# The output's products over attention's columns go ahead of the convolution's, whose rows are normalised from the banks

## The diff under test

- The output's weight is loaded in tiles of 256 rows by 512 columns instead of 512 rows by 256 columns, so that a tile belongs to one pair of column blocks (`p`) and one half of the output (`n`).
- The first five of these tiles are split at the heads of the attention tiles instead of after attention.
- Attention's columns are transposed, scaled and split as soon as attention is normalised. TensorE then transposes the convolution's rows, and multiplies attention's columns (`p` of 0 and 1) into the banks of the output's first half; the convolution's columns (`p` of 2 and 3) are added to them later, and the second half follows. Each matmul is 512 columns wide.
- The convolution's rows are normalised straight from their banks, with one root for all rows, gain and bias taken in the same passes as mean and factor; the second factor too has one root for all. SiLU and squares go row tile by row tile, with the last squares on VectorE.
- The low parts of the merge's columns take one pass from the bank instead of two.

Longer runs of removed lines are left out below, as they stand in the listing of the kernel before.

```diff
@@ -330,7 +330,11 @@
 
     def attend_loads(l, name):
         load_chunks(f"qkv {name}", A["w_in_2"][l], *[(c0, CHUNK) for c0 in QKV], *U_CHUNKS)
-        load_chunks(f"w_o {name}", A["w_o_2"][l], *O_CHUNKS)
+        for n in range(2):
+            for p in range(KD // 2):
+                load_split(f"w_o {name}", ("w_o", name, n, p),
+                           A["w_o_2"][l][2 * p * P:(2 * p + 2) * P, n * BANK:(n + 1) * BANK].rearrange("(k p) n -> p k n", p=P), (2, BANK))
 
     def peer_loads(l, name):
         load_chunks(f"pq {name}", A["peer_wq_2"][l], *O_CHUNKS)
...
 
-    def bank_of_row_chunk(j, i):
-        return 2 * i + j if j < 2 else 2 * j + i
+    def bank_of_output(n, i, t):
+        return 4 * n + 2 * i + t
+    def bank_of_merge(i, j):
+        return 2 * i + j if j < 2 else 4 + 2 * i + j - 2
...
+    def fed_beside(name, i, t):
+        return -(-SPLITS * (NT * i + t + 1) // (NT * ATTENDS[name][2]))
...
@@ -1196,6 +1207,41 @@
                               lambda h, j: val_rows[:, j, (h // G4) * DH:(h // G4 + 1) * DH], qk.bufs, beside)
             while convolved[0] < len(DIAGONALS):
                 convolve()
+            def merge_cols(i, pairs):
+                for j in pairs:
+                    bank = bank_of_merge(i, j)
+                    claim(bank, "merge", name, i, j)
+                    for h in range(2):
+                        for t in range(NT):
+                            rows = qk.o_attn[i] if j < 2 else qk.o_conv[i]
+                            c0 = (2 * (j % 2) + h) * P
+                            said = tensor.transpose(psum[bank][:, h * SEQ + t * P:h * SEQ + (t + 1) * P], rows[:, t, c0:c0 + P], ident[:])
+                    said.then_inc(*T.mark(("filled", "merge", name, i, j)))
+            def output(n, i, t, pairs):
+                bank = bank_of_output(n, i, t)
+                if pairs[0] == 0:
+                    claim(bank, "w_o", name, n, i, t)
+                ts = slice(i * SEQ + t * P, i * SEQ + (t + 1) * P)
+                for p in pairs:
+                    tile = ("w_o", name, n, p)
+                    tensor.wait_ge(*after("split", tile))
+                    tensor.wait_ge(*after("cols", name, "merge", i, p))
+                    said = product(psum[bank][:, :], [x for h in range(2) for x in pieces(at(all_cols, slice(None), 2 * p + h, ts),
+                                                                                          at(parts_of(tile), slice(None), h))],
+                                   first=(p == 0), last=(p == KD // 2 - 1))
+                    filled = [("filled", "w_o", name, n, i, t)] if p == KD // 2 - 1 else []
+                    used = [("split_used", tile)] if (i, t) == (full - 1, NT - 1) else []
+                    if filled or used:
+                        said.then_inc(*T.mark(*(filled + used)))
+            tiles_out = [(i, t) for i in range(full) for t in range(NT)]
+            for i in range(full):
+                tensor.wait_ge(*after("merge normed", name, "attn", i))
+                merge_cols(i, (0, 1))
             tensor.wait_ge(*after("conv pool", name))
             tensor.wait_ge(*after("conv", name))
             for c in TENSOR_BLOCKS:
@@ -1207,22 +1253,15 @@
                     for c in range(NC):
                         said = tensor.transpose(psum[bank][:, c * P:(c + 1) * P], qk.y[:, c, i, t * P:(t + 1) * P], ident[:])
                     said.then_inc(*T.mark(("filled", "conv rows", name, i, t)))
+            for i, t in tiles_out:
+                output(0, i, t, (0, 1))
             for i in range(full):
-                tensor.wait_ge(*after("merge normed", name, "attn", i))
                 tensor.wait_ge(*after("merge normed", name, "conv", i))
...
+                merge_cols(i, (2, 3))
+            for i, t in tiles_out:
+                output(0, i, t, (2, 3))
+            for i, t in tiles_out:
+                output(1, i, t, range(KD // 2))
 
         def peer(name):
             b = pe[name]
@@ -2004,10 +2043,28 @@
                 turns[0] += 1
 
             def merge_norm(i):
                 for t in range(NT):
+                    r, ms = tiny(1, "rstd", "merge", "attn", name, i, t), tiny(1, "ms", "merge", "attn", name, i, t)
                     src = qk.o_attn[i][:, t, :]
-                    r = rms_factor(src, QW, qk.scratch, RMS_EPS, "merge", "attn", name, i, t)
+                    then().tensor_tensor_reduce(qk.scratch, src, src, 1.0 / QW, 0.0, ALU.mult, ALU.add, ms).then_inc(*V.step())
+                    then().tensor_scalar(r, ms, RMS_EPS, None, ALU.add).then_inc(*V.mark(("to_root", "merge", "attn", name, i, t)))
+                for t in range(NT):
+                    r, src = tiny(1, "rstd", "merge", "attn", name, i, t), qk.o_attn[i][:, t, :]
+                    vector.wait_ge(*after("root", "merge", "attn", name, i, t))
+                    then().reciprocal(r, r).then_inc(*V.step())
                     then().tensor_scalar(src, src, r, None, ALU.mult).then_inc(*V.mark(("merge normed", name, "attn", i)))
+            def merge_lo(i, j):
+                vector.wait_ge(*after("cols_hi", name, "merge", i, j))
+                for h in range(2):
+                    k = 2 * j + h
+                    hi, lo = at(all_cols, slice(None), k, slice(i * SEQ, (i + 1) * SEQ))
+                    events_now = [("cols", name, "merge", i, j), ("read", "merge", name, i, j)]
+                    then().scalar_tensor_tensor(out=lo, in0=psum[bank_of_merge(i, j)][:, h * SEQ:(h + 1) * SEQ],
+                                                scalar=qk.beta[:, k:k + 1], in1=hi.bitcast(F32), op0=ALU.mult, op1=ALU.subtract
+                                                ).then_inc(*(V.mark(*events_now) if h else V.step()))
 
             for i in range(full):
                 nk = KEY_AT[streams[i][0]] + SEQ
@@ -2016,63 +2073,73 @@
                         then().reciprocal(qk.inv, sums).then_inc(*V.step())
                         then().tensor_tensor(qk.o_attn[i][:, t, :].rearrange("p (h d) -> p h d", h=8), ps,
                                              bcast(qk.inv.unsqueeze(2), [P, 8, DH]), ALU.mult).then_inc(*V.mark(event))
+                    feed(f"w_o {name}", 0, fed_beside(name, i, t))
                     attention(f"a{i}{t} {name}", Q_HEADS, nk, DH ** -0.5, None, qk.bufs, finish, beside)
                 merge_norm(i)
...
+            c = TENSOR_BLOCKS[1]
+            vector.wait_ge(*after("filled", "conv sum", name, c))
+            then().tensor_scalar(qk.y[:, c, 0:full, :],
+                                 psum[6 + TENSOR_BLOCKS.index(c)][:, 0:full * SEQ].rearrange("p (s t) -> p s t", s=full),
+                                 qk.cw[:, c, CONV_K:], None, ALU.add).then_inc(*V.mark(("read", "conv sum", name, c)))
+            vector.wait_ge(*after("loaded", f"beta {name}"))
             for i in range(full):
...
+                for j in range(2):
+                    merge_lo(i, j)
+            rows = [(i, t) for i in range(full) for t in range(NT)]
+            n = len(rows)
+            stats, mv = tiny(6 * n, "stats", "conv", name), tiny(2 * n, "mv", "conv", name)
+            rstd, sums, factor = tiny(n, "rstd", "conv", name), tiny(n, "sums", "conv", name), tiny(n, "rstd", "merge", "conv", name)
+            for m, (i, t) in enumerate(rows):
+                vector.wait_ge(*after("filled", "conv rows", name, i, t))
+                then().bn_stats(stats[:, 6 * m:6 * m + 6], psum[4 + 2 * i + t][:, :]).then_inc(*V.step())
+                then().bn_aggr(mv[:, 2 * m:2 * m + 2], stats[:, 6 * m:6 * m + 6]).then_inc(*V.step())
+            then().tensor_scalar(rstd, mv[:, 1::2], LN_EPS, None, ALU.add).then_inc(*V.mark(("to_root", "conv", name)))
             bg, bb = vector_of(f"conv g {name}"), vector_of(f"conv b {name}")
             vector.wait_ge(*after("loaded", f"conv g {name}"))
             vector.wait_ge(*after("loaded", f"conv b {name}"))
+            for m, (i, t) in enumerate(rows):
+                dst, last = qk.o_conv[i][:, t, :], m == n - 1
+                then().scalar_tensor_tensor(out=dst, in0=psum[4 + 2 * i + t][:, :], scalar=mv[:, 2 * m:2 * m + 1], in1=bg[:, 0:CONV_W],
+                                            op0=ALU.subtract, op1=ALU.mult).then_inc(
+                    *V.mark(("read", "conv rows", name, i, t), *[("vector_used", f"conv g {name}")] * last))
+                if m == 0:
+                    vector.wait_ge(*after("root", "conv", name))
+                    then().reciprocal(rstd, rstd).then_inc(*V.step())
+                then().scalar_tensor_tensor(out=dst, in0=dst, scalar=rstd[:, m:m + 1], in1=bb[:, 0:CONV_W], op0=ALU.mult, op1=ALU.add
+                                            ).then_inc(*V.mark(("conv_affine", name, i, t), *[("vector_used", f"conv b {name}")] * last))
+            i, t = rows[-1]
+            vector.wait_ge(*after("conv silu", name, i, t))
+            src = qk.o_conv[i][:, t, :]
```

(79 more changed lines are left out.)

## The computation

```python
def rms(x):
    xf = x.astype(jnp.float32)
    return (xf * lax.rsqrt(jnp.mean(xf * xf, axis=-1, keepdims=True) + EPS)).astype(x.dtype)

def layer_norm_2(x, g, b):
    xf = x.astype(jnp.float32)
    mu = jnp.mean(xf, axis=-1, keepdims=True)
    var = jnp.mean(jnp.square(xf - mu), axis=-1, keepdims=True)
    return ((xf - mu) * lax.rsqrt(var + 1e-5)).astype(x.dtype) * g + b

def conformer_conv(u, conv_w, conv_b, ln_g, ln_b):
    a, gate = jnp.split(u, 2, axis=-1)
    g = a * jax.nn.sigmoid(gate)
    y = lax.conv_general_dilated(
        g, conv_w[:, None, :], window_strides=(1,),
        padding=[(CONV_KERNEL // 2, CONV_KERNEL // 2)],
        dimension_numbers=('NWC', 'WIO', 'NWC'),
        feature_group_count=CONV_WIDTH) + conv_b
    return jax.nn.silu(layer_norm_2(y, ln_g, ln_b))

def merge_groups(o_attn, o_conv, beta_attn, beta_conv, w_o):
    o = jnp.concatenate([rms(o_attn) * beta_attn, rms(o_conv) * beta_conv], axis=-1)
    return o @ w_o

def second_block(...):
    ...
    for l in range(DEPTH):
        ...
        o_attn = attend_latent(q, jnp.concatenate([kc, k], axis=1), jnp.concatenate([vc, v], axis=1))
        o_conv = conformer_conv(u, conv_w[l], conv_b[l], ln_g[l], ln_b[l])
        x = x + g1 * merge_groups(o_attn, o_conv, beta_attn[l], beta_conv[l], w_o[l])
        x = x + g2 * peer(modulate(x, sh2, s2), peer_wq[l], peer_keys[l], peer_u[l], peer_v[l])
        if not last:
            oc_attn = attend_context(qc, kc, vc)
            oc_conv = conformer_conv(uc, conv_w[l], conv_b[l], ln_g[l], ln_b[l])
            h_ctx = h_ctx + cg1 * merge_groups(oc_attn, oc_conv, beta_attn[l], beta_conv[l], w_o[l])
            ...
```

## Baseline

| | before |
|---|---|
| median of 3 runs | 4130.2 us (4125.07 to 4133.19) |
| the profiled execution's own time | 4133.93 us |
| its span | 4132.6 us |
| TensorE matmul busy | 3739.3 us (90%) |
| VectorE busy | 2938.2 us (71%) |
| ScalarE busy | 1716.4 us (42%) |
| GpSimd busy | 580.2 us (14%) |
| TensorE's mean granted clock | 0.936 |

### One profiled run, no edit

One profiled execution on the slowest core, in us unless ns is written; L12 is line 12 of the kernel. 1 busy time (PEld: TensorE's weight loads), 2 busy tenths in 40 slices (PEclk: granted clock), 3 DMA queues, 4 the chain that ended last, 5 costly groups with the idle time before them and its releaser, 6 DMA issues.

```text
span 4132.6 us, 54345 instructions
## 1 busy us (share of the span) xinstructions
PE 3739.3 (90%) x20193; PEld 3089.6 (75%) x20193; DVE 2938.2 (71%) x4781; ACT 1716.4 (42%) x2499; POOL 580.2 (14%) x574
## 2 busy tenths in 40 slices
PE   7799998887899799789999998999989699999997
PEld 4568876446788675679989996877767699997776
DVE  3446982124569876559999987899987599956665
ACT  2235762122457622233345462333332345654443
POOL 0000000000000035001222223444415001110000
PEclk9899999776899998899999999999989899999999
DMA  5376965431779510126778799999940267778885
GB/s 182 97 262 200 363 246 162 143 102 38 250 235 362 205 48 3 41 87 197 233 239 279 255 326 360 380 382 389 388 165 29 87 217 237 259 249 279 266 273 166
DMA packets 377799, 897.02 MB, mean 217 GB/s; under 512 B 32928, under 2 KB 172752, under 8 KB 372160
## 3 DMA queue, kind: packets, MB, share of 16 engines
q1 hardware_dynamic: 319424, 664.65, 47.5%
q0 software_dynamic: 54944, 224.81, 15.2%
q10 hardware_dynamic: 3168, 4.07, 0.3%
HBM read 808.49 MB, written 84.93 MB: 216 GB/s over the span
## 4 chain that ended last, share of the span: by engine, by line
PE 63%; DVE 26%; DMA 5%; ACT 4%; issue 2%; ACTq 0%; DVEq 0%; POOLq 0%
PE bank L703 50%; DVE split_lo L1393 8%; PE bank L806 5%; DMA weight<-in_peer_v 4%; ACT split_hi L2352 2%; PE bank L1176 2%; PE bank L760 2%; DVE arena L2216 2%; DVE arena L2108 1%; DVE rounded L2272 1%; PE bank L769 1%; DVE arena L2102 1%; DVE arena L2104 1%; DVE arena L2221 1%; DVE arena L2182 1%
## 5 line engine op out<-in xcount | busy, mean ns | idle before, releaser
L1393 DVE TENSOR_TENSOR split_lo<-weight,split_hi 128x1024 fp32r<-128x1024 f32 x718 | 864.8, 1214 | 358.9 <-ACT split_hi L2352 356.0
L703 PE MATMUL bank<-split_hi,rounded 128*128 128x512 f32 x3200 | 1028.9, 395 | 33.6 <-DVE rounded L2272 27.4
L2352 ACT ACTIVATE split_hi<-weight 128x1024 fp32r<-128x1024 f32 x718 | 747.8, 1051 | 643.6 <-PE bank L703 576.5
L703 PE MATMUL bank<-x_cols_hi,split_hi 128*128 128x256 f32 (+2 forms) x2400 | 766.7, 319 | 28.8 <-DVE x_cols_lo L1908 10.4
L703 PEld LDWEIGHTS bank<-split_hi,rounded 128*128 128x128 f32 x3200 | 603.7, 189 | 204.1 <-DVE rounded L2272 70.8
L703 PE MATMUL bank<-x_cols_lo,split_hi 128*128 128x256 f32 (+2 forms) x2400 | 755.6, 315 | 0.0
L703 PE MATMUL bank<-x_cols_hi,split_lo 128*128 128x256 f32 (+2 forms) x2400 | 755.4, 315 | 0.0
L703 PE MATMUL bank<-split_lo,rounded 128*128 128x512 f32 x1600 | 626.6, 392 | 0.0
L703 PEld LDWEIGHTS bank<-x_cols_hi,split_hi 128*128 128x128 f32 x2400 | 466.2, 194 | 38.8 <-DVE x_cols_lo L1908 10.8
L703 PE MATMUL bank<-split_hi,x_cols_hi 128*128 128x512 f32 (+4 forms) x1296 | 454.3, 351 | 36.6 <-DVE x_cols_lo L1908 11.2
L703 PEld LDWEIGHTS bank<-x_cols_lo,split_hi 128*128 128x128 f32 x2400 | 465.4, 194 | 5.4 <-issue 0.2
(11 more groups left out here) (344 smaller groups left out, 4296.6 us busy)
## 6 DMA issues: line engine op xcount, KB each, us to landing
weight<-in_peer_u_t SPq DMA_DIRECT2D x256, 512.0 KB, 4.2
weight<-in_peer_v SPq DMA_DIRECT2D x256, 512.0 KB, 7.5
arena<-in_moe_gate_up SPq DMA_DIRECT2D x196, 512.0 KB, 5.3
weight<-in_w_mod SPq DMA_DIRECT2D x96, 512.0 KB, 4.5
arena<-in_moe_w_down SPq DMA_DIRECT2D x88, 512.0 KB, 5.6
weight<-in_moe_gate_up SPq DMA_DIRECT2D x60, 512.0 KB, 5.3
act_both<-arena POOLq DMA_DIRECT2D x64, 384.0 KB, 5.8
weights_both<-arena POOLq DMA_DIRECT2D x24, 1024.0 KB, 8.6
```

Source lines behind the costliest of these rows:

```text
L703: said = tensor.matmul(o, lhsT, rhs, start=(first and i == 0), stop=(last and i == len(pairs) - 1))
L1393: vector.tensor_tensor(lo, w, hi.bitcast(F32), ALU.subtract).then_inc(*V.mark(("split", tile)))
L2352: scalar.activation(parts_of(tile)[0], shaped(weight_of(tile), tiles[i][1]), ACT.Copy).then_inc(*S.mark(("split_hi", tile)))
```

## Forecast, written ahead of the run

TensorE waits behind VectorE's serial chain after attention, then one run of output products sets the end. Savings of 27 us two-stream and 18 us one-stream, less 10 us given back, net 35 us: 4095 us, range 4078 to 4114 us.

## On the chip

The edit saved 0.92% of the run time.

| | before | after |
|---|---|---|
| median | 4128.36 us (4125.07 to 4133.19, 4 runs) | 4090.67 us (4087.04 to 4095.03, 4 runs) |
| ratio | | 0.9908, 95% interval 0.9891 to 0.9925 |
| span of the profiled execution | 4132.6 us | 4088.5 us |
| TensorE matmul busy | 3739.3 us, 20193 matmuls | 3724.2 us, 19905 matmuls |
| TensorE's mean granted clock | 0.936 | 0.941 |

The change saves 37.7 us, 0.9%. TensorE's busy time fell by only 15 us: most of the gain is time in which it stood still. First the page of the kernel after, its engine line.

A forecast was written before the change was run, and what follows sets the result against it.

The forecast's parts named there:

- The early products: Output projection: a quarter of the products runs while the convolution is normalised, saving 11.5 us in two-stream, 5.5 us in one-stream.
- The shorter normalisation: First transposed convolution rows to merge transposes: fewer, shorter passes and two roots save 7 us two-stream, about 4 us one-stream.
- The splits off the merge path: Behind attention, before the convolution's rows: five splits of the output's weight leave the path, 5.78 us in each attend stage.
- Transposes and column splits: Merge path: half of 6.29 us of transposes (3.1 us) leaves in two-stream, about 3 us with column splits in one-stream.
- one-stream sum of 18 us: One-stream path: 5.78 us of splits, about 3 of transposes and column splits, 5.5 of products, about 4 of normalisation.
- What is given back in attention: Attention tile heads: splits delay VectorE's row maxima, 6 us a stage if nothing hides them; 10 of 12 us counted.
- The way to end slower: Early products at 0.50 clock delay convolution transposes 8 and 4 us, attention loses 45 us: about 4142 us; slower, chance 0.03.
- The sum: Both attend stages: 45 us saved on the paths, less 10 us given back in attention, net 35 us.

## Looking back

### Why the prediction was right

Main cause: in each of the two attend stages (one with two streams, one with one) TensorE used to stand still while VectorE and ScalarE normalised the convolution, and then did all output products in one run that set the end. A quarter of these products now runs in that wait, and the wait is shorter. Issuing the early products late again, and nothing else, made the kernel 17.6 us slower (4108.23 against 4090.67 us), 14.3 us of it in the two merges, the stretches from attention's last value to the end of the stage. Bringing back the old normalisation alone made it 14.7 us slower (4105.36 us). With both of these and the splits undone the kernel took 4120.83 us against some 4130 us before the change, so about three quarters of the gain lie in these three. The remaining 9.4 us stay with attention's columns transposed and split early, low parts in one pass and wider matmuls, which no run took apart.

- **The early products** were put at 11.5 us in the two-stream stage; undone alone they gave 10.9 us. In the trace the run that sets the end is 13.4 us shorter, since matmuls of 512 columns save another 2.5 us: 192 of them take 43.60 us, where 384 of 256 columns took 46.07. Those are 0.227 us against 0.120 us each, as if a fixed part of about 13 ns stood in each matmul. This is an estimate from two widths, and weight loads were busy for 45.84 us of the narrow run, so they may set its pace instead. The Trainium skill, "TensorE: Matmul & The Clock Gate", section "Wait — 56ns, not 53.3ns?", gives columns over the clock plus about 2.5 ns from start to start. The trace agrees that it is more than columns over the clock, but is about 11 ns above that sum at both widths. In the one-stream stage the same step was put at 5.5 us and was too large: undone alone it gave 3.5 us, and the closing run became only 1.7 us shorter, from 21.14 to 19.43 us, as its clock was lower (see below).
- **The shorter normalisation** was put at 7 us and 4 us. The stretch from the first transposed rows to the merge transposes went from 22.0 to 14.4 us in the two-stream stage, and from 13.2 to 9.5 us in the other; brought back alone, the old code cost 9.2 and 3.6 us by stage, as its two-stream stretch then took 24.4 us, 2.4 us more than before the change. Eight fused passes of 0.76 us replace two copies, four scalings and four passes of 1.24 us; the four roots of the normalisation, one after another, became one. The last root keeps its ScalarE table load of 1.28 us on the chain. The Trainium skill, "ScalarE activation tables: per-element evaluation and per-set limits", section "What a function is on this engine", puts functions of different sets one load of 1283 ns apart; this case's trace agrees, with 1283 ns.
- **The splits off the merge path** were put at 5.8 us a stage. With them back behind attention the merges were 6.3 us (two-stream) and 3.6 us (one-stream) longer. The one-stream term was too large, because without the splits VectorE waits for 1.7 us while TensorE transposes and ScalarE copies.
- **Transposes and column splits** were put at 3.1 and about 3 us. The two-stream transposes fell by 2.6 us, from 6.29 to 3.68. In the one-stream stage the stretch from the merge transposes to the closing products fell by 5.0 us, from 8.2 to 3.2. That made up for most of what the early products lacked there, so the one-stream sum of 18 us came near its measured 16.2 us partly by luck.
- **What is given back in attention** was mis-sized in its distribution: 10 us over two stages, about 5 each. It was 0.4 us in the two-stream stage, where VectorE has 51.3 us of waits for TensorE when the splits stand elsewhere, and their time comes out of these. It was 5.1 to 7.0 us in the one-stream stage, where the waits hardly shrank (16.6 to 15.8 us). So the move of the splits pays in the first stage (5.9 us) and loses in the second: by stage lengths, that stage with its splits back behind attention was 3.8 us shorter in one run and 1.5 us in another.
- **The clock.** The way to end slower was that the early products run at half clock and overstay the wait. They did not: in the two-stream stage TensorE goes on behind attention with no wait above 1 us, the window in which they begin had a granted clock of 1.00, and they end 5.8 us before the normalised rows are there. The clock fell behind them instead. TensorE waited for these 5.8 us, and the transposes that follow ran at 0.52, near the lower of its two levels (1.2 of 2.4 GHz), before the last run of the two-stream stage had 1.00. In the one-stream stage the last 72 matmuls took 19.43 us at a mean clock of 0.85, 3.1 us more than at 0.227 us each.
- **The sum** of 35 us compares with 37.7 us by the medians. By the stages it is 27.8 us in the two-stream stage, and 10.5 us in the one-stream stage when the second profile of the kernel before is taken (215.6 against 205.1 us); against the first profile (211.5 us) it is 6.5 us. The stage between them differed by 1.6 us and the rest by 0.9 us in the first two profiles; over all eight profiles the stage between varied from 1284.3 to 1289.2 us with nothing changed in it.

What stays open: how much of the longer one-stream attention is the splits themselves and how much the clock. With the splits inside it took 163.1 to 164.8 us in three profiles, with a granted clock of 0.50 or 0.51 over the 8 us behind them. Without them it took 153.5 to 158.2 us in five profiles, with 1.00 at that place in one and 0.55 to 0.79 in four. So the dip comes without the change too (the two profiles of the unchanged kernel differ by 4.1 us), but it was deepest with the splits there, and no run here controls it. Over all eight profiles the cost lies between 4.9 and 11.3 us.

### What to carry to other kernels

When an engine waits for one half of a sum's operands, split the sum by operand, not by output columns, lay the weight tiles out to match, and let the half that is ready accumulate first; the gain is the work that fits into the wait. Before moving work "beside" a stage, read the waits of the engine that will carry it there: the same five splits were nearly free where VectorE waited 51 us, and cost 5 us or more where it waited 17 us in short pieces. Take a second profile of the unchanged kernel before explaining a stage that differs by a few microseconds.

### What the runs showed of the hardware that was not expected

- Two executions of the same unchanged kernel differed by 8.0 us up to the start of the first attend stage (1428.3 and 1420.3 us), while both merges agreed within 0.1 us. Over eight profiles the peer stage, in which nothing was changed, varied by 4.9 us.
- TensorE's granted clock was near its lower level in stretches in which it was busy nearly all the time: in the second profile of the kernel before, 8.00 us of 8.00 busy at a granted clock of 0.57. In the changed kernel's one-stream attention the clock was 0.82 over the 6.7 us with the splits, in which TensorE worked for 2.2 us, and 0.51 over the 8.0 us behind them, in which it worked for 7.3 us: most of the lower clock is seen behind the lull and not in it.

```profile
3102.30:3109.00 6.70, 2.19 (x7) 0.67 (x4) 5.22 (x7) 5.00 (x7) 6.53 (x6) 0.82 0.39 111
3109.00:3117.00 8.00, 7.30 (x18) 4.68 (x19) 5.15 (x10) 2.60 (x7) 7.58 (x10) 0.51 0.28 105
```
